# A hybrid-attention layer on 8 cores: both first key pairs take each x tile in turn, three groups' queries are projected earlier, and GpSimd stores the bias rows

**Profile.** The page is one execution under the profiler, slowest core; times in us unless marked ns, Lnnn a source line. Parts: engine busy times, 40 slices in busy tenths (PEclk is TensorE's granted clock), DMA queues, the critical chain, the costliest instruction groups (busy, mean ns, idle before and its releaser), DMA issues.

```text
span 194.4 us, 3399 instructions; the slowest of 8 cores (193.4 to 194.4 us)
## 1 busy us (share of the span) xinstructions
PE 186.5 (96%) x1358; PEld 126.5 (65%) x1358; DVE 56.0 (29%) x109; ACT 61.2 (31%) x130; POOL 41.3 (21%) x62
## 2 busy tenths in 40 slices
PE   7998999999999999999999999999999999999990
PEld 3276669989886999788879786533333333666660
DVE  0299340246995300601232411101021020200001
ACT  3486821358224615210256574240000000000011
POOL 3002000999999840100000111001000000000001
PEclk9969999999999999999999999999999999999999
DMA  4999969999999995395999999999999999999702
GB/s 93 288 312 297 328 179 274 303 249 298 316 343 344 346 338 174 111 292 169 269 310 308 294 375 325 312 332 362 328 311 336 336 314 318 343 355 334 228 3 54
DMA packets 17636, 54.42 MB, mean 280 GB/s; under 512 B 2710, under 2 KB 3130, under 8 KB 17620
## 3 DMA queue, kind: packets, MB, share of 16 engines
q1 hardware_dynamic: 16480, 52.96, 85.4%
q0 software_dynamic: 816, 0.84, 1.9%
q10 hardware_dynamic: 324, 0.40, 0.8%
HBM read 53.90 MB, written 0.29 MB: 279 GB/s over the span
## 4 chain that ended last, share of the span: by engine, by line
PE 57%; issue 30%; DMA 4%; SPq 3%; DVE 1%; POOL 1%; ACT 1%; POOLq 0%; ACTq 0%
PE ps L1231 12%; PE ps L1233 11%; PE ps L1232 11%; PE ps L1238 9%; DMA raw<-in_weights 4%; SPq L833 2%; PE ps L1361 2%; PE ps L1389 2%; PE ps L1376 2%; PE ps L1256 1%; PE ps L1257 1%; PE ps L1259 1%; PE ps L1269 1%; DVE w_lo L1075 1%; PE ps L1404 1%
## 5 line engine op out<-in xcount | busy, mean ns | idle before, releaser
L1239 PE MATMUL ps<-raw,h 128*64 128x128 f32 (+2 forms) x120 | 30.6, 400 | 0.0
L1238 PE MATMUL ps<-raw,h 128*64 128x128 f32 (+2 forms) x120 | 30.5, 400 | 0.0
L1231 PE MATMUL ps<-w_hi,h 128*128 128x256 f32 (+1 forms) x96 | 28.2, 294 | 0.0
L1232 PE MATMUL ps<-w_lo,h 128*128 128x256 f32 (+1 forms) x96 | 27.0, 281 | 0.0
L1233 PE MATMUL ps<-w_hi,h 128*128 128x256 f32 (+1 forms) x96 | 27.0, 281 | 0.0
L1238 PEld LDWEIGHTS ps<-raw,h 128*64 128x64 f32 x120 | 14.1, 137 | 12.6 <-issue 11.4
L801 DVE TENSOR_TENSOR w_lo<-raw,w_hi 128x1024 fp32r<-128x1024 f32 (+1 forms) x12 | 16.0, 1347 | 19.7 <-ACT w_hi L938 19.7
L1231 PEld LDWEIGHTS ps<-w_hi,h 128*128 128x128 f32 x96 | 18.1, 189 | 2.4 <-issue 2.2
L1232 PEld LDWEIGHTS ps<-w_lo,h 128*128 128x128 f32 x96 | 18.2, 189 | 0.0
L1233 PEld LDWEIGHTS ps<-w_hi,h 128*128 128x128 f32 x96 | 18.1, 189 | 0.0
L1231 PE MATMUL ps<-h,w_hi 128*128 128x512 f32 (+1 forms) x48 | 17.6, 366 | 0.0
(11 more groups left out here) (178 smaller groups left out, 357.9 us busy)
## 6 DMA issues: line engine op xcount, KB each, us to landing
raw<-in_weights SPq DMA_DIRECT2D x53, 512.0 KB, 16.9
tile_slots<-in_weights SPq DMA_DIRECT2D x16, 512.0 KB, 13.0
split_slots<-in_weights SPq DMA_DIRECT2D x15, 512.0 KB, 13.3
raw<-in_weights SPq DMA_DIRECT2D x11, 256.0 KB, 14.8
raw<-in_x_turned SPq DMA_DIRECT2D x8, 256.0 KB, 6.8
raw<-in_weights SPq DMA_DIRECT2D x2, 520.0 KB, 9.6
bias<-in_weights SPq DMA_DIRECT2D x2, 512.0 KB, 12.8
vals<-in_weights SPq DMA_DIRECT2D x2, 512.0 KB, 15.5
```

Source lines behind the costliest of these rows:

```text
L1231: pe.matmul(bank, a[0], b[0], start=first, stop=False)
L1232: pe.matmul(bank, a[0], b[1], start=False, stop=False)
L1238: pe.matmul(bank[side_rows(0), :], rows, low, start=start, stop=stop)
L1239: return pe.matmul(bank[side_rows(1), :], rows, high, start=start, stop=stop)
```

**Old kernel.**

| what | value |
|---|---|
| median of 3 runs | 195.84 us (195.32 to 216.69) |
| the profiled execution's own time | 196.18 us, span 194.4 us |
| spans of the 8 cores | 193.4 to 194.4 us |
| busy on core 6: PE / ACT / DVE / POOL | 186.5 / 61.2 / 56.0 / 41.3 us |
| HBM read | 53.90 MB, 279 GB/s over the span |

**Reference program.**

```python
h = rmsnorm(x, norm1_g)
qa, ka, va, qb, kb, vb, qc, kc, vc, qd, kd, vd, fd = split(h @ w_in)
o_a = dilated_mixture(qa, ka, va)         # group A: dilated windows, mixed
o_b = moba_attn(qb, kb, vb)               # group B: block-sparse, top-k blocks
o_c = banded_attn(qc, kc, vc, sinks)      # group C: sliding window, 2 kv heads
o_d = forgetting_attn(qd, kd, vd, log_sigmoid(fd + f_bias))   # group D
x = x + group_rmsnorm(concat(o_a, o_b, o_c, o_d)) @ w_out
h = rmsnorm(x, norm2_g)
x = x + (silu(h @ w_gate) * (h @ w_up)) @ w_down      # D_FF = 2816
out = rmsnorm(x, final_g)
```

**Patch.** The order of the first loads and of their splits is now one list: x tiles 0 and 1 come after the first half of the first key weight, then the first half of the second key weight, x tiles 2 and 3, the two second halves, and the other four x tiles. TensorE makes both key pairs of group D together, tile of x by tile of x; the small products that spread the `future` and the gain row over the partitions, which stood before the keys, stand between the first two tiles of the first pair and those of the second, and VectorE copies their results after the bias table. GpSimd, not the load queue, stores the bias rows. The queries of C, A and B are projected and turned between the keys and values of A, ahead of C's and A's scores, and their weights are loaded earlier. B's values are spread further over the attention. The four products that turn the gate rows are transposes.

```diff
+FIRST_LOADS = ((0, 0, (0, 1)), (1, 0, (2, 3)), (0, 1, ()), (1, 1, (4, 5, 6, 7)))
 def pieces():
...
-    order += [(kind, g, part) for kind, g in (("k", GROUP_A), ("v", GROUP_A), ("k", GROUP_B), ("q", GROUP_C), ("v", GROUP_B),
-                                              ("q", GROUP_A), ("q", GROUP_B)) for part in range(2)]
+    for g, before in ((GROUP_C, ()), (GROUP_A, (("k", GROUP_A, 0),)), (GROUP_B, (("k", GROUP_A, 1),))):
+        order += [*before, *(("q", g, half) for half in range(2))]
+    order += [(kind, g, part) for kind, g in (("v", GROUP_A), ("k", GROUP_B), ("v", GROUP_B)) for part in range(2)]
...
-    for p, half, tiles in ((0, 0, (0, 1, 2, 3)), (0, 1, (4, 5, 6, 7)), (1, 0, ()), (1, 1, ())):
+    for p, half, tiles in FIRST_LOADS:
         step("split_first", p, half)
...
-    step("keep_gain")
...
     step("table")
+    step("keep_spread")
...
     step("mask_bias")
+    project_q(GROUP_C)
     project_k(GROUP_A, 0)
+    turn_q(GROUP_C)
     job("turn_vc")
     step("drain_turned_vc")
+    project_q(GROUP_A)
     project_k(GROUP_A, 1)
+    turn_q(GROUP_A)
     scores(GROUP_D)
     exp(0)
     exp(1)
+    project_q(GROUP_B)
     project_v(GROUP_A, (0,))
     turn(0)
     turn(1)
+    turn_q(GROUP_B)
     project_v(GROUP_A, (1,))
...
     turn_mix(GROUP_D)
-    project_k(GROUP_B, 1)
-    project_q(GROUP_C)
-    project_v(GROUP_B, (0,))
-    turn_q(GROUP_C)
-    project_q(GROUP_A)
     scores(GROUP_C)
     exp(2)
     exp(3)
-    turn_q(GROUP_A)
-    project_v(GROUP_B, (1,))
+    project_k(GROUP_B, 1)
     turn(2)
+    turn(3)
     scores(GROUP_A)
-    turn(3)
+    exp(4)
+    exp(5)
+    project_v(GROUP_B, (0,))
     values(2)
-    exp(4)
-    project_q(GROUP_B)
     values(3)
-    exp(5)
     step("load_x_rows")
     turn(4)
-    turn_q(GROUP_B)
-    project_v(GROUP_B, (2,))
+    project_v(GROUP_B, (1,))
...
     exp(7)
+    project_v(GROUP_B, (2,))
+    values(5)
     project_v(GROUP_B, (3,))
-    values(5)
...
         def spread_bank(row):
-            return ps[:, TURN + 1 if row == 0 else PROJ_BANKS[2], :]
+            return ps[:, FIRST_BANKS[-1 - row], :]
...  @block.sync
-            sp.wait_ge(rows_ready, 2)
-            sp.dma_start(bias_rows.ap(), rows).then_inc(rows_stored, 16)
...  @block.gpsimd
+                elif e[0] == "table":
+                    pool.wait_ge(rows_ready, 2)
+                    pool.dma_start(bias_rows.ap(), rows).then_inc(rows_stored, 16)
...  @block.vector
-            dve.wait_ge(rows_spread, 1)
-            dve.tensor_copy(valid, spread_bank(0)).then_inc(future_kept, 1)
...
-                elif e[0] == "keep_gain":
+                elif e[0] == "keep_spread":
+                    dve.wait_ge(rows_spread, 1)
+                    dve.tensor_copy(valid, spread_bank(0)).then_inc(future_kept, 1)
                     dve.wait_ge(rows_spread, 2)
                     dve.tensor_copy(gain_rows[:], spread_bank(1)).then_inc(gain_kept, 1)
...  @block.tensor
-            pe.wait_ge(zeros_ready, 3)
-            pe.wait_ge(row_landed, 32)
-            ... the spread products, now in spread_rows()
+            def first_keys():
+                units = [(0, 0), (0, 1), (1, 0), (1, 1)] + [(a, k) for k in range(2, NK) for a in range(2)]
+                for a, k in units:
+                    p, bank = PIECE_AT["k", GROUP_D, a], bank_of(("project_k", GROUP_D, a))
                     (hi, lo), (x_high, x_low) = weight(p, k * P, P), rows_of(k, 0, NT)
+                    if (a, k) == (1, 0):
+                        spread_rows()
                     if k == 0:
                         pe.wait_ge(first_lo[p], 1)
                     elif k == NK // 2:
...  gates
-                        mm = pe.matmul(ps[0:HEADS_D, TURN, t * P:(t + 1) * P], vals[:, 0, t, GROUP_COLS:V_COLS], ident,
-                                       start=True, stop=True)
+                        mm = pe.transpose(ps[0:HEADS_D, TURN, t * P:(t + 1) * P], vals[:, 0, t, GROUP_COLS:V_COLS], ident)
```

More of the change, by code:

```diff
@@ L833, in load_x @@
                 sp.dma_start(x_raw[k], x_turned[k]).then_inc(x_landed[k], 16)
[L835 to L843, removed]
+            for p, half, tiles in FIRST_LOADS:
+                load_first(p, half)
+                if (p, half) == (0, 0):
+                    sp.dma_start(vec[:], vectors).then_inc(vec_landed, 16)
+                for k in tiles:
+                    load_x(k)
             load(2)
@@ L1217, in _ @@
                 pe.matmul(ps[:, VALUE, :], q_turned[:, 0:2, :], q_turned[:], start=True, stop=True)
-            pe.wait_ge(zeros_ready, 3)
-            pe.wait_ge(row_landed, 32)
-            pe.matmul(spread_bank(0), ones_row, future_row, start=True, stop=True).then_inc(rows_spread, 1)
-            for side in range(2):
-                mm = pe.matmul(spread_bank(1)[side_rows(side), :], ones_row[:, 0:OWN], gain_row[:, side * SEQ:(side + 1) * SEQ],
-                               start=True, stop=True)
-            mm.then_inc(rows_spread, 1)
             def weight(p, at, width):
@@ L1244, in rows_of, with spread_rows @@
                 return h[:, tiles, k, 0, :], h[:, tiles, k, 1, :]
-            def first_keys(a):
-                p, bank = PIECE_AT["k", GROUP_D, a], bank_of(("project_k", GROUP_D, a))
-                for k in range(NK):
+            def spread_rows():
+                pe.wait_ge(zeros_ready, 3)
+                pe.wait_ge(row_landed, 32)
+                pe.matmul(spread_bank(0), ones_row, future_row, start=True, stop=True).then_inc(rows_spread, 1)
+                for side in range(2):
+                    mm = pe.matmul(spread_bank(1)[side_rows(side), :], ones_row[:, 0:OWN], gain_row[:, side * SEQ:(side + 1) * SEQ],
+                                   start=True, stop=True)
+                mm.then_inc(rows_spread, 1)
+            def first_keys():
+                units = [(0, 0), (0, 1), (1, 0), (1, 1)] + [(a, k) for k in range(2, NK) for a in range(2)]
+                for a, k in units:
+                    p, bank = PIECE_AT["k", GROUP_D, a], bank_of(("project_k", GROUP_D, a))
                     (hi, lo), (x_high, x_low) = weight(p, k * P, P), rows_of(k, 0, NT)
+                    if (a, k) == (1, 0):
+                        spread_rows()
                     if k == 0:
@@ L1259, in first_keys @@
                     mm = pe.matmul(bank, hi, x_low, start=False, stop=k == NK - 1)
-                mm.then_inc(pieces_used, 1)
+                    if k == NK - 1:
+                        mm.then_inc(pieces_used, 1)
             for e in EVENTS:
@@ L1284, in _ @@
                 elif e[:2] == ("project_k", GROUP_D):
-                    first_keys(e[2])
+                    if e[2] == 0:
+                        first_keys()
                 elif e[0] in ("project_k", "project_vc"):
@@ L1299, in _ @@
                     wait_bank(pe, e)
-                    if (g, t) == (GROUP_D, 0):
+                    if (g, t) == (GROUP_D, 2):
                         pe.wait_ge(gain_kept, 1)
+                    elif (g, t) == (GROUP_D, 3):
+                        pe.wait_ge(future_kept, 1)
                     for k in range(NK):
@@ L1342, in _ @@
                     pe.wait_ge(table_landed, 48)
-                    pe.wait_ge(future_kept, 1)
                     for part, (at, width) in enumerate(((0, SEQ), (SEQ, ROW - SEQ))):
```

**After the run.** Run time went up by 1.4%.

| | before | with the change |
|---|---|---|
| median | 195.78 us (4 runs, from 195.32, one of them 216.69) | 198.75 us (4 runs, 198.37 to 199.08) |
| ratio, 95% interval | | 1.0137 (1.0089 to 1.0185) |
| profiled execution, its own time and span | 196.18 us, 194.4 us (core 6) | 198.37 us, 196.6 us (core 3) |
| spans of the cores | 193.4 to 194.4 us | 193.7 to 196.6 us |

The kernel became 1.4% slower by the ratio; 193.8 us had been forecast. Executions in which the cores of a die ran some 20 us longer are left out everywhere but in the median of 195.78 us, and where only one or two others are left their times are given singly.

A forecast was written before the change was run, and what follows sets the result against it. TensorE was taken as the bound; 1.25 us from the opening, 0.5 us from the transposes and 0 to 0.3 us from the queries made about 2 us, so 195.84 becomes 193.8 us, range 192.0 to 195.7.

The forecast's parts named there:

- The keys end at 22.2 us: Opening: first product at 7.35 us plus 2.1, 1.0 and 48 x 0.244 us gives 22.2 against 23.45 us, 1.25 us gained.
- 1 us of gaps: Opening: TensorE's waits because the first two x tiles arrive no faster than before, put at 1 us.
- If the slow pace stays, 0.5 us gained: Opening: if the first products still run at half pace, the gain is 0.5 us instead of 1.25 us.
- a slow pace that goes away: Opening: if the first products no longer run at half pace, the gain is nearer 2 us.
- priced by their length, 2.1 us: Opening: the spread products now stand inside the key stretch and add 2.1 us to it.
- Queries moved ahead: Behind the keys: same TensorE work, buffers free earlier; counted with the store on GpSimd as 0 to 0.3 us gained.
- crowded the short chains of the attention: Attention: one way the early queries' weights might stall TensorE by 3 us, giving 197 us; slower by over 2% got 0.03.
- The loads fill the hole: DMA queue, empty at 78 to 80 us: buffers come free earlier, so loads fill it and their end stays ahead of TensorE.
- TensorE bounds the kernel: Whole kernel: TensorE is busy for 186.5 of 194.4 us, so only its work or idle time that goes away counts.
- The transposes, "0.5 us gained": Gate rows: the matmul form took 0.96 us, four transposes of the same width 0.44 us, so 0.5 us gained.

**Why the prediction was wrong.**

**The main cause.** TensorE's clock fell to half its rate (a granted clock of 0.50) in the opening, which costs more with the change than before. The products that spread two rows over the partitions now stand between the first key products and the rest; behind their start the clock falls on six of eight cores, for 3.4 us on five and for 6.8 us on the slowest, and no wait is left there to hide it. The keys of the slowest core ended at 24.84 us instead of 23.38 us. From the first spread product to the end of the keys that core took 15.1 us, where the cores that kept the clock took 12.0 us: 3.1 us. Before the change the same comparison gives no loss at all. With the spread products put back ahead of the keys, and nothing else altered, the kernel took 196.35 us instead of 198.75 us; some 1.4 us of that is won by cores at full clock too, as is told below, and the rest goes with the long stretch, which no core has then. The second cause is the new order of the queries: behind the keys the rest of the kernel takes 0.73 to 0.96 us more on every core, in spite of 0.61 us won by the transposes. Both put back at once was not run.

**"The keys end at 22.2 us" was right for a core at full clock and wrong for the time.** The sum of the first start, the spread products, 1 us of gaps and 48 products was met by the two cores that kept the clock, at 22.24 and 21.93 us. The metric is the slowest of eight cores. Six lost the clock; five started the table product, which follows the keys, at 23.33 to 23.95 us, one at 24.84 us.

**"If the slow pace stays, 0.5 us gained" is the step that failed: the half clock was priced too low.** The sum puts all 48 products at the full pace of 0.244 us, so it already has the slow pace gone; the 1.3 us by which the first pair was slower than the second before (7.17 against 5.86 us) would have to be added if it stayed, and then nothing is gained, not 0.5 us. For the same reason nothing more was to be had from a slow pace that goes away, where the forecast has nearly 2 us. That the loss can be larger than before was not in the forecast at all. Before, three cores that kept the clock waited 1.28 to 1.39 us for the weight of the second pair, and the five that lost it used that wait up, in part or in whole; the half clock cost nothing. In the new order no such wait is left, so one stretch costs 1.5 to 1.6 us and the long one on the slowest core 3.1 us. And it can be long: at 12.5 to 17.5 us the granted clock of that core was 0.50 throughout, where before it was back at 0.93 in 12.5 to 15 us. What TensorE did before the clock fell at 11.4 us was, in order, six key products with waits between them and 1.7 us of one-row products, while the profile has it busy for all of 10 to 12.5 us. Filling those waits with products of zeros left the kernel at 198.76 us, with the long stretch on one core. Moving the one-row products to the end of the keys moved the fall there, on six of eight cores, and cost 200.89 us. Putting them first left one short stretch on four cores.

The Trainium skill, "TensorE: Matmul & The Clock Gate", Part 1, says that "the default state is throttled, and activity releases the throttle", with half and full rate as the two states. The granted clock of 0.50 and 1.00 agrees, with products 0.43 and 0.23 us apart. The same section puts the cost of the ramp below 1% of a typical kernel and says that it varies from run to run. The fall here comes after the clock had been at 1.00 (7.5 to 10 us), so it is not that first ramp, and it is larger: 24.84 - 21.93 = 2.91 us between two cores of one execution is 1.5% of the kernel. The slowest of eight cores takes the unlucky draw: in each of the four executions one to three cores had a mean granted clock of 0.979 or 0.980, as the profiled core 3, and they are the longest of each, at 196.4 to 197.3 us.

**The spread products were priced by their length, 2.1 us, and that was right for where the change puts them.** What the forecast did not ask is what their old place would be worth with the new order of the tiles. Ahead of the keys, that time passes while x tile 0 is on its way, and the cores that kept the clock started the table product at 20.50 to 20.82 us. Between the tiles it comes on top of the waits: 21.93 and 22.24 us. That is some 1.4 us between cores at full clock.

**Queries moved ahead, "0 to 0.3 us gained", was wrong.** With their old order put back, the rest behind the keys took 165.06 to 165.32 us against 166.6 us: the move costs 1.3 to 1.6 us. TensorE's work is indeed the same. But the move left less room between a product and the drain that frees its bank: A's queries now wait 0.81 us for the bank of A's first keys, which VectorE drains behind the decay chain of group D, and two values products stand back to back, with 0.51 us for the mix between them. By TensorE's start-to-start times the first place costs 1.05 us and the values products 0.69 us, and the turns give 0.41 us back. What mending the two waits alone would give is not shown: moving the decay and one values product took one wait away and shortened the other, but made a new one of 5.8 us and a kernel of 205.49 us. The forecast named this way ("crowded the short chains of the attention") for a slower kernel of 197 us, at a stall of 3 us, and left it outside its range.

**"The loads fill the hole" was wrong, and cost nothing.** The hole grew: from 75 to 120 us the DMA engines were busy for 0.55, 0.62 and 0.72 of the time, against 0.51, 0.99 and 1.01. The key and value pieces that hold their buffers until they are split come later in the order, and the queue waited 37.8 us for VectorE's splits, before 22.2 us. But that TensorE bounds the kernel was right: it waited for no load behind the opening, and the last landed near 187 us, some 5 us before TensorE's last product ended (before: near 184 us, between 5 and 6 us ahead).

**The transposes, "0.5 us gained", were right:** 0.97 us became 0.36 us.

The sum forecast was 1.25 + 0.5 + 0.15 = 2 us gained. Between the two profiled executions it was 1.46 us lost in the opening, 0.61 us gained by the transposes and 1.35 us lost by the rest of the order: 2.2 us lost, and 3.0 us between the medians.

**What to carry to other kernels.**

When a stretch starts on a clock that can fall, price a reordering on the slowest core with the half clock on it, and ask which wait has been hiding it: the new opening ended its keys 0.5 us earlier on the average core at full clock (22.09 against 22.61 us) and 1.5 us later on the core that counts. Try small one-row products first where TensorE waits anyway: here, ahead of the dense part they gave 196.35 us, inside it 198.75 us and behind it 200.89 us. Before moving a product forward, look up whose drain frees its bank and what stands ahead of that drain on its engine.

**What was not expected of the hardware.**

- One-row products fill TensorE's time and the profile counts it as busy, yet the clock fell to half behind their start, wherever they stood: on six of eight cores between the key products, on six of eight behind them, and on four to six of eight with them ahead of the keys (five in the kernel before, six with the old opening put back, four with the tiles in turn). Their place decides when the fall comes and whether a wait hides it, and not whether it comes. They are not its only cause: one core of eight lost the clock in the opening without them, behind waits of 0.66, 0.47 and 1.06 us.
- Products of zeros in the two gaps ahead of them (0.59 us each in TensorE's timeline) changed nothing: 198.76 us against 198.75 us.
- The half clock is drawn per core and execution: the mean granted clock of core 2 was 0.993, 0.994, 0.987 and 0.979 in the four executions with the change. The middle of the span never had it, except around a wait of 5.8 us that one experiment made, when all eight cores fell.
- Why some cores lose the clock for twice as long stays open. In the profiled executions it was seen on one core with the change and on one with the fillers, on four with the old order of the queries, on two with the spread products behind the keys, and on no core of the three kernels that have them ahead of the keys.
